# Expert retrieval on eight cores: twelve instead of eight opening tiles of u rows get dots for all tokens, and comparisons run in tile order

### Which function is being tuned?

```python
def peer_ffn(h, w_pq, sub_keys, u_tab, v_tab):
    ...
    expert = (jnp.take_along_axis(i1, pos // K, axis=-1) * N_KEYS
              + jnp.take_along_axis(i2, pos % K, axis=-1))
    gate = jax.nn.softmax(top, axis=-1)
    ...
        u = u_tab[et]
        act = jax.nn.gelu(jnp.einsum('td,tkd->tk', xt, u))
        return jnp.einsum('tk,tkd->td', gt * act, v_tab[et])
```

### What was edited?

The first 12 u tiles, not 8, take the way over TensorE; 20 tiles keep the dot on VectorE. Tiles 12 to 31 are compared with the first 1,536 picks, not 1,024. Tiles 6 to 11 skip u rows that repeat any earlier pick (tiles 6 and 7 skipped none before, tiles 8 to 11 only repeats of the first 8 tiles). Comparisons run in the order 0 to 31 instead of 0 to 5, 8 to 31, 6, 7, with other buffers, another split between the two engines and another PLAN; the accumulator of gates is 384 columns wide instead of 256. `same` and `mg` cover 20 tiles instead of 24.

```diff
--- before.py
+++ after.py
@@ -90,15 +90,15 @@
 kv*2 q_rope gate kv cx fold kv q_rope glu*2 kr kr_fold kv_T glu*2 q_rope_T q_abs kv_T q_abs fold kr_T q_abs
 proj_s*2 q_abs proj_s*2 scores proj_s*2 probs_T*2 out_lat*2 proj_s out_lat*2 value*4 fold proj_a*2 proj_s proj_a*2
 own proj_a gains proj_a*11 gains mix_T out*16 norm h_T h_rep  peer*4 gains*2 peer*2 keys exp peer*3 spread peer
-keys line ga*2 exp ga*2 peer*3 spread ga*4 uf peer keys line ga exp gm*9 ga*2 uf peer*2 ga spread gm ga*2 uf*2 keys
-line gm*2 exp tr ga gm*2 spread tr ga line pd gm*2 ga*2 dot uf*2 tr pd fo gm*2 ga*2 dot uf tr pd fo gm*2 ga*2 dot
-uf tr pd fo gm*2 ga*2 dot*2 uf tr pd fo gm*2 ga*2 dot uf tr pd fo gm*2 ga*2 dot*2 uf tr pd fo gm*2 ga*2 dot uf pd
-fo gm*2 ga*2 fo gm*2 gelu dot same dot*2 weigh dot same mg flag take dot flag same mg turned dot flag dot flag put
-same mg dot flag dot same mg vrow dot same gelu mg vrow dot flag dot weigh same mg vrow*2 dot flag same mg vrow
-dot*2 flag same mg vrow same take mg turned vrow same flag put mg vrow same flag mg vrow same gelu mg vrow same
-take mg turned vrow weigh put flag same mg vrow same mg vrow same flag mg take vrow same mg turned vrow put same
-flag mg vrow same mg vrow same flag mg take vrow same mg turned vrow put same flag mg vrow same mg flag mg take
-turned put vrow*12 norm
+keys line ga*2 exp ga*2 peer*3 spread ga*4 uf peer keys line gm*6 ga*2 uf exp gm*2 peer ga*2 uf gm*4 peer ga*2
+spread uf ga keys line gm*2 ga uf exp tr ga gm spread gm tr ga line pd uf tr pd fo gm*2 ga dot ga uf tr pd fo gm*2
+ga dot ga uf tr pd fo gm*2 ga dot ga uf tr pd fo gm*2 ga dot ga uf tr pd fo gm*2 ga dot ga uf tr pd fo gm*2 ga dot
+ga uf gelu tr pd fo gm*2 ga dot ga uf tr pd fo gm*2 dot flag dot tr pd fo dot flag dot tr pd fo dot flag dot take
+pd fo fo gelu flag*2 turned dot weigh flag same dot put same mg vrow dot same mg vrow flag dot weigh same mg vrow
+dot same mg flag take vrow dot same mg turned vrow dot same put mg vrow gelu same flag mg vrow weigh same mg vrow
+same flag mg take vrow same mg turned vrow put same flag mg vrow same mg vrow same flag mg take vrow same mg turned
+vrow put same flag mg vrow same mg vrow same flag mg take vrow same mg turned vrow put same flag mg vrow mg flag
+take turned put vrow*13 norm
 """
 
 def schedule():
@@ -180,7 +180,7 @@
 
 TILES = PAIRS * PER
 HALF_T = TILES // 2
-FIRST = PER
+FIRST = 3 * PER // 2
 REST = TILES - FIRST
 QUARTER = P * FIRST // 4
 PIECES = [(n, h) for n in range(FIRST, TILES) for h in range(n // HALF_T, 2)]
@@ -190,9 +190,10 @@
 NEXPERT = NKEY * NKEY
 FAR = 4.0 * NEXPERT
 SWEPT_BY_VECTOR = {n for n in range(17, TILES, 2)}
-FIRST_ORDER = [*range(AHEAD + 2), *range(FIRST, TILES), *range(AHEAD + 2, FIRST)]
+FIRST_ORDER = [*range(TILES)]
+SKIP_U = MORE
 FIRST_NTH = {n: i + 1 for i, n in enumerate(FIRST_ORDER)}
-FIRST_BY_VECTOR = {8, 9, 14, 15, *range(18, TILES)} - {21, 25, 29}
+FIRST_BY_VECTOR = {7, 9, 11, 15, 16, *range(18, TILES)} - {21, 25, 29}
 
 
 def sweep(n, h):
@@ -205,12 +206,10 @@
          for q, x in enumerate(SWEEPS)}
 FIRST_SWEPT = {n: sum((m in FIRST_BY_VECTOR) == (n in FIRST_BY_VECTOR) for m in FIRST_ORDER[1:FIRST_NTH[n]])
                for n in FIRST_ORDER[1:]}
+SEEN = AHEAD + 2
+SEEN_HOME = [i % (AHEAD - 1) for i in range(HALF_T + 2 - SEEN)]
+SEEN_HOME += [(i + AHEAD - 1) % AHEAD for i in range(TILES - HALF_T - 2)]
 FIRST_DIAG = {n: i + 1 for i, n in enumerate([n for n in FIRST_ORDER if n < FIRST])}
...
@@ -292,8 +295,8 @@
         b_in, c_in = bc_in[:, 0:2], bc_in[:, 2:4]
         z_own = at("z_own", 160, [P, STILES, 2, TO])
         same = [at(f"same{i}", kib, [P, P * HALF_T]) for i, kib in enumerate((160, 198.5, 72))]
-        seen = [at(f"seen{i}", kib, [P, P * (i + 1)]) for i, kib in enumerate((72, 72.5, 73.5, 75, 77, 160))]
-        ahead = [at(f"ahead{i}", 80 + 4 * i, [P, P * FIRST]) for i in range(AHEAD)]
+        seen = [at(f"seen{i}", kib, [P, P * (i + 1)]) for i, kib in enumerate((72, 72.5, 73.5, 75, 77, 92))]
+        ahead = [at(f"ahead{i}", kib, [P, P * FIRST]) for i, kib in enumerate((80, 86, 160, 198.5))]
         flipped = [at(f"flipped{i}", kib, [P, KC, P]) for i, kib in enumerate((72, 144))]
         dots = [at(f"dots{i}", 70 + i / 2, [P, P]) for i in range(2)]
         picks = at("picks", 176, [P, TILES * P])
@@ -386,7 +389,7 @@
         own_g = at("own_g", 168, [P, TILES, TO])
         own_w = at("own_w", 144, [P, REST, TO])
         sum_w = at("sum_w", 206.5, [P, TILES, TO])
-        sum_rows = [at("sum_rows0", 192, [P, 2, QUARTER]), at("sum_rows1", 214.5, [P, 512])]
+        sum_rows = [at("sum_rows0", 192, [P, 512]), at("sum_rows1", 214.5, [P, 512])]
         earlier = at("earlier", 210.5, [P, P])
         none = at("none", 211, [P, TO])
         later = at("later", 217, [P, P])
@@ -484,11 +487,12 @@
             return before[-1] + 1 if before else 0
 
         def seen_of(n):
-            return seen[n] if FIRST_NTH[n] <= len(seen) else ahead[(FIRST_NTH[n] - len(seen) - 1) % AHEAD]
+            return seen[n] if FIRST_NTH[n] <= SEEN else ahead[SEEN_HOME[FIRST_NTH[n] - SEEN - 1]]
 
         def seen_used(n):
 
-            return max(FIRST_NTH[n] - AHEAD, 0) if FIRST_NTH[n] > len(seen) + AHEAD else 0
+            k = FIRST_NTH[n] - SEEN - 1
+            return max([SEEN + 1 + i for i in range(k) if SEEN_HOME[i] == SEEN_HOME[k]], default=0)
 
         fold_bank, gelu_bank = small[(USE["norm", 1] + 1) % 2], small_of(("norm", 1))
         dot_bank = [bub[1], fold_bank]
@@ -727,6 +731,8 @@
                     if n == 1:
                         act.wait_ge(s_lined, 2)
                         act.wait_ge(s_later, 1)
+                    elif n == PER:
+                        act.wait_ge(s_lined, 4)
                     if seen_used(n):
                         act.wait_ge(s_added, seen_used(n))
                     act.activation(seen_of(n)[:, w], picks[:, w], ACT.Square,
@@ -762,6 +768,7 @@
                     if n == FIRST:
                         act.wait_ge(s_pick, 2 * PAIRS)
                         act.wait_ge(s_lined, 2 * PAIRS)
+                        act.wait_ge(s_added, TILES)
                     mine = [y for y in SWEEPS if y[0] == n and n not in SWEPT_BY_VECTOR]
 
                     for y in mine:
@@ -785,7 +792,8 @@
                 elif kind == "gelu":
                     b = FIRST // PER + rest[0]
                     act.wait_ge(s_dot, PER * (b + 1) - FIRST)
-                    act.activation(wgt[:, b, :], dot[:, b].rearrange("p h q -> p (h q)"),
+                    c0 = max(FIRST - PER * b, 0)
+                    act.activation(wgt[:, b, c0:], dot[:, b].rearrange("p h q -> p (h q)")[:, c0:],
                                    ACT.Gelu_apprx_tanh).then_inc(s_gel, 1)
 
         @block.gpsimd
@@ -880,8 +888,8 @@
                 n = PER * b + i
                 if w == "v":
                     pool.wait_ge(s_keep, n // 2 + 1)
-                elif n >= FIRST:
-                    pool.wait_ge(s_new, (n - FIRST) // 2 + 1)
+                elif n >= SKIP_U:
+                    pool.wait_ge(s_new, (n - SKIP_U) // 2 + 1)
                 elif i == 0:
                     pool.wait_ge(s_idx, b + 1)
                 if g >= SLOTS:
@@ -895,7 +903,7 @@
                         pool.wait_ge(s_dot, n0 - FIRST + 1)
                 else:
                     pool.wait_ge(s_used, LAST_UNIT[GATHER_HOME[g]] + 1)
-                if w == "u" and n < FIRST:
+                if w == "u" and n < SKIP_U:
                     at_ = bass.IndirectOffsetOnAxis(ap=idx[:, b, i // 4, i % 4:i % 4 + 1], axis=0)
                     pool.indirect_dma_start(out=slot(g)[:], out_offset=None, in_=a["experts"],
                                             in_offset=at_).then_inc(s_gath[GATHER_SLOT[g]], 16)
@@ -1284,6 +1292,8 @@
                     mine = pick[:, n // PER, n % PER:n % PER + 1]
                     if n % PER == 0:
                         dve.wait_ge(s_pick, 2 * (n // PER) + 2)
+                    if n == PER:
+                        dve.wait_ge(s_lined, 4)
                     if n == 0:
                         dve.wait_ge(s_lined, 2)
                         dve.wait_ge(s_later, 1)
@@ -1299,11 +1309,17 @@
                                           accum_out=count[:, n, 1:2]).then_inc(s_seen["D"], 1)
                 elif kind == "uf":
 
-                    n = FIRST + 2 * rest[0]
+                    n = SKIP_U + 2 * rest[0]
                     w = slice(n, n + 2)
+                    if n < FIRST:
+                        dve.wait_ge(s_first, FIRST_DIAG[n + 1])
                     for m in (n, n + 1):
                         dve.wait_ge(*first_swept(m))
-                    dve.scalar_tensor_tensor(rest_u[:, w], count[:, w, 1], FAR, pick[:, n // PER, n % PER:n % PER + 2],
+                    again = count[:, w, 1]
+                    if n < FIRST:
+                        step(dve.scalar_tensor_tensor(total[:, w], count[:, w, 0], -1.0, again, ALU.add, ALU.add))
```

(46 more changed lines are left out.)

### What did one profiled run look like?

How to read it: one execution, slowest core, us unless ns; L and a number is a source line. 1 busy time by engine, 2 the same in 40 slices (tenths; PEclk the granted TensorE clock), 3 DMA queues, 4 the chain that set the end, 5 groups by cost and what they waited for, 6 DMA issues and landing times.

```text
span 601.6 us, 8130 instructions; the slowest of 8 cores (596.6 to 601.6 us)
## 1 busy us (share of the span) xinstructions
PE 478.9 (80%) x3108; PEld 219.0 (36%) x3108; DVE 251.2 (42%) x746; ACT 189.2 (31%) x317; POOL 188.9 (31%) x253
## 2 busy tenths in 40 slices
PE   0899779989899979796865558678999666798694
PEld 0544224345644334453110003245677411132142
DVE  6830000035799110200000011688879996874202
ACT  3601213100311225211010002157576797963000
POOL 2299898700026120000000001031336544433310
PEclk9999979969899989889765557777688755888798
DMA  8999999999999999999999999999999999999991
GB/s 249 336 337 340 339 334 321 339 337 340 337 338 331 327 333 342 340 339 334 328 334 337 342 338 341 332 325 333 334 336 331 326 322 331 338 330 332 331 328 48
DMA packets 28185, 195.39 MB, mean 325 GB/s; under 512 B 4073, under 2 KB 4201, under 8 KB 4498
## 3 DMA queue, kind: packets, MB, share of 16 engines
q1 hardware_dynamic: 18432, 131.89, 65.6%
q0 software_dynamic: 9216, 61.61, 30.7%
q10 hardware_dynamic: 498, 1.37, 0.7%
HBM read 200.10 MB, written 0.26 MB: 333 GB/s over the span
## 4 chain that ended last, share of the span: by engine, by line
PE 42%; DMA 24%; DVE 14%; issue 9%; ACT 6%; POOL 4%; POOLq 0%; DVEq 0%; ACTq 0%
DMA extra<-in_stream 10%; PE bank L1492 10%; PE bank L1480 9%; DMA ring<-in_stream 5%; PE bank L1502 5%; DMA ring<-in_experts,rest_of 3%; DMA extra<-in_experts,rest_of 2%; POOL ring L906 2%; PE bank L1582 2%; POOL extra L906 2%; DVE ahead L1298 2%; PE bank L1667 2%; ACT same L782 1%; PE bank L1474 1%; PE bank L1870 1%
## 5 line engine op out<-in xcount | busy, mean ns | idle before, releaser
L1480 PE MATMUL bank<-ring,hT 128*32 128x512 f32 x376 | 52.8, 655 | 10.9 <-DMA ring<-in_stream 10.3
L1492 PE MATMUL bank<-ring,hT 128*128 128x512 f32 x128 | 60.5, 629 | 1.2 <-DMA ring<-in_stream 1.2
L1829 PE MATMUL bank<-same,own_w 128*32 128x512 f32 (+2 forms) x184 | 39.9, 712 | 15.7 <-ACT same L782 15.7
L871 POOL IOTA later<- 128x128 f32 x1 | 0.2, 238 | 147.9 <-ACT hT L695 147.9
L1027 DVE TENSOR_TENSOR ssm_m<-bank,bb_rows 128x512 f32<-128x512 f32 x16 | 10.3, 683 | 69.4 <-PE bank L1582 69.3
L1492 PEld LDWEIGHTS bank<-ring,hT 128*128 128x128 f32 x128 | 25.3, 202 | 35.2 <-issue 34.3
L775 ACT ACTIVATE same<-picks,pick_m 128x2048 f32<-128x2048 f32 (+11 forms) x23 | 29.5, 1307 | 16.9 <-PE bank L1829 16.9
L1315 DVE SCALAR_TENSOR_TENSOR ring<-ring,h_rep 128x2048 f32<-128x2048 f32 x15 | 34.3, 2290 | 0.0
L1870 PE MATMUL bank<-ring,sum_w 128*32 128x512 f32 x144 | 27.3, 751 | 6.3 <-DMA ring<-in_experts,rest_of 6.3
L554 ACT ACTIVATE dev<-dev 128x2 f32<-128x2 f32 (+2 forms) x5 | 1.0, 203 | 92.4 <-DVE dev L1097 90.2
L906 POOL DMA_INDIRECT ring<-in_experts,rest_of x18 | 20.8, 1153 | 28.4 <-issue 22.9
(11 more groups left out here) (382 smaller groups left out, 951.9 us busy)
## 6 DMA issues: line engine op xcount, KB each, us to landing
ring<-in_stream SPq DMA_DIRECT2D x93, 1024.0 KB, 23.1
extra<-in_stream SPq DMA_DIRECT2D x29, 1024.0 KB, 27.7
x<-in_x SPq DMA_DIRECT2D x2, 1024.0 KB, 8.3
bc_in<-in_ssm_bc SPq DMA_DIRECT2D x1, 1024.0 KB, 15.7
keysT<-in_keysT ACTq DMA_DIRECT2D x1, 1024.0 KB, 11.7
ring<-in_kr SPq DMA_DIRECT2D x1, 512.0 KB, 17.5
ring<-in_experts,rest_of POOLq DMA_INDIRECT x18, 14.2
out<-res SPq DMA_DIRECT2D x1, 256.0 KB, 2.2
```

The costliest lines, as they stand in the source:

```text
L1480: last = pe.matmul(o, source[stage](k), w[:, 512 * j:512 * (j + 1)], start=p == 0, stop=p == parts - 1)
L1492: last = pe.matmul(o[t][:], hT[:, 4 * p + j, t * P:(t + 1) * P], w[:, 512 * j:512 * (j + 1)], start=p == 0 and j == 0, stop=p == 3 and j == 3)
L1829: last = pe.matmul(o[32 * j:32 * (j + 1), c:wide], own_w[:, n - FIRST, :], piece[:, at_ + c:at_ + wide], start=n == FIRST, stop=n == first ...
```

### How fast was the old version?

| | |
|---|---|
| time, median of 3 runs | 603.2 us (602.33 to 604.22) |
| profiled execution | 603.44 us, span 601.6 us on its slowest core (596.6 to 601.6) |
| busy share of the span | PE 80%, VectorE 42%, ScalarE 31%, GpSimd 31% |
| DMA | 195.39 MB moved, mean 325 GB/s |
| chain that ended last, by engine | PE 42%, DMA 24%, VectorE 14%, issue 9%, ScalarE 6%, GpSimd 4% |

### What was predicted before the run?

The DMA engines were taken to bound the kernel where the change acts, so only bytes count: 603.2 - 2.3 us for 0.78 MB less = 600.9 us. It predicted 601.0 us, range 598.6 to 604.8.

### Did it help?

Slower: a run takes 1.8% more time than it did.

With the change the kernel takes 613.56 us (median of 6 runs, 613.0 to 616.43) against 602.96 us for the kernel before in the same runs: 1.0183 times as long, 95% interval 1.0161 to 1.0205. It is slower, where 601.0 us was predicted.

What follows compares the result with a forecast made beforehand.

Steps and rivals of the forecast that it cites:

- The bytes: U row gathers: more skipped repeats save 0.74 tile or 0.78 MB, 2.3 us at 333 GB/s; v rows stay.
- the DMA engines bound this part: From 440 to 500 us, DMA share 0.99 to 1.00 at 320 to 336 GB/s, so only bytes count.
- slots, and the indices of rows to skip, would come in time: Gathers where the change acts: only bytes count as long as slots come free in time; 3.05 us a slot called hardly slower.
- a steady round of the new first phase: Transposes, two comparisons and one dot take VectorE 6.1 us and free two slots, 3.05 us each, against about 2.95 us.
- a backlog of some 15 us: Gather queue: its backlog, seen in the last v gather's 15.23 us to landing, covers the slightly slower freeing of slots.
- The rival that the prediction named: Around 480 to 500 us TensorE frees slots too late, transfers pause some 5 us, time 606 us; chance of slower 0.18.
- The promised payback: After the first phase, four tiles of full comparisons and merges fall away, paying its extra length back before v slots are needed.

### Why was the prediction wrong?

**The bytes were right.** The forecast was 0.78 MB less of u rows, worth 2.3 us, from evenly spread picks. The gather queue moved 60.72 MB instead of 61.54 MB, averaged over the cores: 0.82 MB less.

**That the DMA engines bound this part was right,** and it decides the case: time in which they stand still is lost. Before, they were idle 0.8 us at most between 440 and 480 us on each core; after, 10.4 us on average over the cores, while the spans grew by 9.2 us on average. Seven variants of the changed kernel show the same, averaged over the cores and against the kernel before in the same group of runs. With 14.3, 11.5, 8.2, 8.2, 7.3, 5.7 and 2.8 us of idle time between 430 and 480 us the spans grew by 11.5, 10.2, 6.5, 6.3, 5.3, 3.3 and 1.5 us, always 1.3 to 2.8 us less than the idle time, where the bytes saved are worth 2.5 us (half of that in the one with 11.5 us, which skips no rows before tile 12).

**The step that failed is that slots, and the indices of rows to skip, would come in time.** The prediction reckoned a steady round of the new first phase (3.05 us a slot against 2.95 us for a gather's bytes) and let a backlog of some 15 us cover the rest. It never followed the start of the phase through the plan. There the change put the comparisons of tiles 12, 13 and 14, 9.2 us of ScalarE, ahead of the copy of the last folded query. TensorE stood 8.14 us for that copy, and VectorE's last selection (the search for the last picks) began at 439.7 us, 15.5 us later than before on the same core. Some 6.4 us of this came from these comparisons, 6.3 us from a query product that itself was late, behind twelve merges of gates instead of nine, and 2.9 us from ahead of the gathers. With only the three comparisons moved to VectorE the selection came 6.6 us earlier, counted from the first gather, and the kernel was about 1.009 times as long as before (two runs, no interval), instead of 1.0183; that the merges made the rest is read from the trace and the order of steps, and no run took it back. The transposes that free the first slots (tile 0 at 444.3 instead of 427.8 us) and the row indices of tiles 14 and 15 stand behind it. So gather 14 went out at 451.7 us instead of 436.5 us, and gather 16 at 462.4 us instead of 443.6 us; the backlog ran dry. On that core 3.9 us of the idle time lie ahead of gather 14, which waited for indices, and 6.9 us ahead of gathers 15 and 16, which waited for slots.

**The main cause of the slower time is therefore the order of the steps around the last selection,** which holds back row indices and first slots. Runs that moved steps or comparisons, with the work and the bytes of the change, show it. With the comparisons and row indices of tiles 12 to 15 moved ahead of the selection, on VectorE, the kernel was 1.0133 times as long as before (1.0104 to 1.0162) instead of 1.0183, with 8.2 us idle instead of 10.5 us on average over the cores. With the transposes of tiles 0 and 1 also moved ahead of what waits for the selection's result it was 1.0103 (1.0052 to 1.0153), 5.7 us idle. With those of tile 2 and the indices of tiles 16 and 17 moved too it was 1.0054 (1.0027 to 1.008), 2.8 us idle. That is 1.3 of the 1.8 points. The gain of single moves is uncertain: the earlier indices gained nothing over the run with three comparisons on VectorE alone. Conversely, with the slots freed early but the indices of tiles 12 to 15 behind the selection, nothing was issued for 15.55 us, and the kernel was 1.0215 times as long.

**The wait of tiles 6 to 11 for their comparisons is not the cause.** Without it, and with 1.3 us more of u rows, the kernel was 1.0185 times as long as before (1.0134 to 1.0237), the same as the change.

**The rival that the prediction named had one of the two waits right, but not its source.** It was that TensorE frees slots too late around 480 to 500 us, at 606 us. Gathers did wait for slots that TensorE freed late, but for the first ones, whose transposes stood behind the selection, and only after the wait for indices. The rounds, once under way, kept up: in the changed kernel gathers 16 to 31 left in 40.4 us, 2.7 us each, less than the 2.95 us that a gather's bytes were reckoned to take, and the DMA share was 1.00 between 480 and 500 us. The gap sits some 30 us earlier and was twice as deep as the 5 us put there.

**The promised payback did not matter.** That four tiles fewer are compared and merged later could not bring back DMA time: the engines were full from 480 us on in either kernel. On core 2 gathers ran 15.2 us late at tile 14, 18.8 us at tile 16, 13.2 us at the first v gather and 16.1 us at the last.

**What stays open.** Even the best order was 0.5% slower than the kernel before, not 0.4% faster. A gap of 0.8 to 5.0 us is left, in which on the slowest core gather 17 waits for the dot of tile 12 and gather 18 for the transposes of tile 3, both still behind the last selection. With twelve of the first 14 slots held by tiles that only transposes free, instead of eight, this start may be slow by nature, or a still better order may remove the gap; no run took that apart. Nor is the gap all of the loss there. The mean span of the eight cores grew by 1.5 us only, but the slowest core, which the metric counts, stood 3.7 us above the mean instead of 2.0 us; why the cores spread is not known. And on core 2 of the changed kernel some 3 us of the 15.9 us that its span grew by are not accounted for by idle DMA time and bytes.

### What carries over to other kernels?

Where DMA engines are the bound, follow each transfer at the seam between two stages to the two things it needs, its slot and its indices, and look in every engine's order for what stands ahead of their producers; a steady-state rate says nothing about the first round. An engine with little busy time (ScalarE was 30% busy here) can still stop the transfers if a long piece of its work is put ahead of a short copy on which a chain hangs. And when one hold is taken away, look for the next one before taking the time as the verdict on the cause: here each move shifted the wait from indices to slots and back.

### What did the runs show of the hardware?

Two things were not expected. The gathers' backlog at the seam was shorter than the time to landing of the last gather suggests. That one took 15.23 us from issue to landing in the kernel before. In the changed kernel gather 13 was issued at 437.33 us, and from 448 to 450 us the DMA share fell to 0.59, then to 0.06: work for some 12 us was queued there, less than the 14.35 us to the start of gather 14. And in the profiled run of the changed kernel cores 2 and 3 moved less between 270 and 300 us (DMA share 0.88 and 0.92, so 3.6 and 2.4 us idle) where the other cores, and all cores before, had 1.00 or so. Six of the seven variants have such a loss of up to 2.4 us on some cores; it is far from the change, and its cause is not known.
